# Sixteen experts' marks made in two parts: the first four experts' before the gather, the others' after the first expert's gate and up

## What was changed

The table of indices is laid out, copied and compared in two parts: the columns of experts 0 to 3 (128 of 512) first, those of experts 4 to 15 (384) later; the table of gates stays whole. The copies now use banks 6 and 7. On TensorE only the first part's copy stands before the gather; the other two copies stand after the first expert's gate and up, ahead of the turning of its hidden rows. On VectorE the other marks and the gates times the marks stand after the first expert's product of gate and up.

```diff
@@ -94,6 +94,9 @@
 GROUP = 4
 NGROUP = NEXP // GROUP
 ROWS = GROUP * CAP
+
+
+SPREADS = ((0, 0, GROUP, 6), (0, GROUP, NEXP, 7), (1, 0, NEXP, 6))
 
 
 
@@ -821,11 +824,15 @@
             fill(ins, name)
             rest_ada(3)
             rest_columns(3)
-            for i in range(2):
-                pe.wait_ge(S_("spread_ready"), 2 * l + i + 1)
-                name = ("spread", l, i)
-                ps = take(pe, name, (4, 0)[i])
-                ins = mm(ps[:, :], ones[0:NEXP, :], spread[:, i, :, :].rearrange("e a b -> e (a b)"),
+
+            def spread_out(part):
+
+                pe.wait_ge(S_("spread_ready"), 3 * l + part + 1)
+                name = ("spread", l, part)
+                what, first, end, bank = SPREADS[part]
+                ps = take(pe, name, bank)
+                ins = mm(ps[:, first * CAP:end * CAP], ones[0:NEXP, :],
+                         spread[:, what, first:end, :].rearrange("e a b -> e (a b)"),
                          start=True, stop=True)
                 fill(ins, name)
 
@@ -835,6 +842,8 @@
                     for t in range(NT):
                         xs_ready(t)
                     freed(pe, ("spread", l, 0))
+                elif (g, half) == (1, 0):
+                    freed(pe, ("spread", l, 1))
                 name = ("xe", l, g, half)
                 ps = take(pe, name, 4 + half)
                 for k in range(4):
@@ -848,7 +857,7 @@
             def turn_gates(g, half):
 
                 if (g, half) == (0, 0):
-                    freed(pe, ("spread", l, 1))
+                    freed(pe, ("spread", l, 2))
                 name = ("gt", l, g, half)
                 ps = take(pe, name, 4 + half)
                 for k in range(2):
@@ -1085,11 +1094,15 @@
                 elif (l, e) == (1, 14):
                     ctx_turn_k()
 
+            spread_out(0)
             for half in range(2):
                 gather(0, half)
             for e in range(NEXP):
                 g, i = divmod(e, GROUP)
                 gate_and_up(e)
+                if e == 0:
+                    for part in (1, 2):
+                        spread_out(part)
                 for part in range(2):
                     if i == 0 and g:
                         scatter(g - 1, part)
@@ -2150,18 +2163,32 @@
                     tick(replace(b, top[:, part], a, -1.0))
             step(copy(topf[:, :], topi[:, :]))
             delta = K("delta")[0:NEXP, :].unsqueeze(2).broadcast_to([NEXP, NEXP, CAP])
-            for i, what in enumerate((topf, top)):
-                tt(spread[:, i, :, :], what[:, :].unsqueeze(1).broadcast_to([NEXP, NEXP, CAP]),
-                   delta, ALU.mult).then_inc(S_("spread_ready"), 1)
-
-            name = ("spread", l, 0)
-            ps = full(dve, name)
-            for t in range(NT):
-                ins = ts(onehot[:, t, :], ps[:, :], K("token")[:, t:t + 1], None, ALU.is_equal)
-                if t == 0:
-                    tick(ins)
-            free(ins, name)
-            freed(dve, name)
+
+            def spread_rows(part):
+
+                what, first, end, _ = SPREADS[part]
+                src = (topf, top)[what]
+                tt(spread[:, what, first:end, :],
+                   src[:, :].unsqueeze(1).broadcast_to([NEXP, end - first, CAP]),
+                   delta[:, first:end, :], ALU.mult).then_inc(S_("spread_ready"), 1)
+
+            def marks_of(part):
+
+                _, first, end, _ = SPREADS[part]
+                cols_ = slice(first * CAP, end * CAP)
+                name = ("spread", l, part)
+                ps = full(dve, name)
+                for t in range(NT):
+                    ins = ts(onehot[:, t, cols_], ps[:, cols_], K("token")[:, t:t + 1], None,
+                             ALU.is_equal)
+                    if t == 0:
+                        tick(ins)
+                free(ins, name)
+
+            spread_rows(0)
+            spread_rows(1)
+            marks_of(0)
+            spread_rows(2)
             gain2 = C("norm2_g", KC * l, KC).unsqueeze(2).broadcast_to([P, KC, ROWS])
 
             def gathered(g, half):
@@ -2174,18 +2201,21 @@
 
             for half in range(2):
                 gathered(0, half)
-            name = ("spread", l, 1)
-            ps = full(dve, name)
-            for t in range(NT):
-                marks = onehot[:, t, :].rearrange("p (g i s) -> p g i s", g=NGROUP, i=GROUP)
-                gates = ps[:, :].rearrange("p (g i s) -> p g i s", g=NGROUP, i=GROUP)
-                tick(tt(gated[:, t, :, 0:GROUP, :], marks, gates, ALU.mult))
-                ins = tt(gated[:, t, :, GROUP:, :], marks[:, :, 0:GROUP - 1, :],
-                         gates[:, :, 0:GROUP - 1, :], ALU.mult)
-                if t == 0:
-                    tick(ins)
-            free(ins, name)
-
+
+            def gates_of():
+
+                freed(dve, ("spread", l, 1))
+                name = ("spread", l, 2)
+                ps = full(dve, name)
+                for t in range(NT):
+                    marks = onehot[:, t, :].rearrange("p (g i s) -> p g i s", g=NGROUP, i=GROUP)
+                    gates = ps[:, :].rearrange("p (g i s) -> p g i s", g=NGROUP, i=GROUP)
+                    tick(tt(gated[:, t, :, 0:GROUP, :], marks, gates, ALU.mult))
+                    ins = tt(gated[:, t, :, GROUP:, :], marks[:, :, 0:GROUP - 1, :],
+                             gates[:, :, 0:GROUP - 1, :], ALU.mult)
+                    if t == 0:
+                        tick(ins)
+                free(ins, name)
             def add_sums(g, t):
 
                 for half in range(2):
@@ -2291,6 +2321,9 @@
                 dve.wait_ge(S_("silu_g_ready"), l * NEXP + e + 1)
                 ps = full(dve, name)
                 free(tt(hidE[:, :], silu_g[:, :], ps[:, 256:512], ALU.mult), name)
+                if e == 0:
+                    marks_of(1)
+                    gates_of()
                 for part in range(2):
                     if i == 0 and g:
                         add_sums(g - 1, part)
```

## The program it belongs to

```python
def expert_choice_ffn(xn, w_router, w_gate, w_up, w_down):
    b, s, d = xn.shape                       # 1, 256, 1024
    cap = CAPACITY_FACTOR * s // N_EXPERTS   # 32
    affinity = jax.nn.softmax((xn @ w_router).astype(jnp.float32), axis=-1)
    gate, idx = lax.top_k(jnp.swapaxes(affinity, 1, 2), cap)
    xe = jax.vmap(lambda xb, ib: xb[ib])(xn, idx)
    hid = (jax.nn.silu(jnp.einsum('becd,edf->becf', xe, w_gate))
           * jnp.einsum('becd,edf->becf', xe, w_up))
    ye = jnp.einsum('becf,efd->becd', hid, w_down) * gate[..., None].astype(xn.dtype)
    return jax.vmap(lambda yb, ib: jnp.zeros((s, d), yb.dtype).at[ib.reshape(-1)].add(yb.reshape(-1, d)))(ye, idx)
```

## The kernel as it stood

| what | value |
|---|---|
| time, median of 3 runs | 2026.95 us (2026.68 to 2028.16) |
| the profiled execution, its own time | 2026.49 us |
| its span | 2024.2 us |
| mean granted TensorE clock | 0.926 |
| busy: PE / PEld / DVE / ACT / POOL | 1709.6 / 1131.5 / 789.5 / 523.8 / 37.7 us |
| DMA, all queues | 629.11 MB, mean 311 GB/s over the span |
| chain that ended last | PE 61%, DMA 29%, ACT 4%, DVE 4% |
| in that chain, waits on the load of `w_up` | 14% of the span |
| gate and up matmuls (L879) | 280.7 us busy, 135.8 us idle before them, 135.4 of it until `w_up` landed |

### Its profile

How to read it: one execution, slowest core, us unless ns; L and a number is a source line. 1 busy time by engine, 2 the same in 40 slices (tenths; PEclk the granted TensorE clock), 3 DMA queues, 4 the chain that set the end, 5 groups by cost and what they waited for, 6 DMA issues and landing times.

```text
span 2024.2 us, 26064 instructions
## 1 busy us (share of the span) xinstructions
PE 1709.6 (84%) x10876; PEld 1131.5 (56%) x10876; DVE 789.5 (39%) x1179; ACT 523.8 (26%) x794; POOL 37.7 (2%) x42
## 2 busy tenths in 40 slices
PE   7999776689888679998669788867679999998998
PEld 6877433245344249776235443523259995557897
DVE  6594311211111045964111011120167775546776
ACT  5633111100000037342100000021153442444433
POOL 0000000000000000000000000000020000000000
PEclk9999888799999889998889989977989999998999
DMA  8469799999999975688999999999935544613541
GB/s 303 173 248 371 306 427 423 427 420 423 421 427 420 427 310 190 227 296 329 381 422 425 421 423 421 425 429 422 416 120 178 195 176 156 249 37 132 206 167 61
DMA packets 124976, 629.11 MB, mean 311 GB/s; under 512 B 5072, under 2 KB 7376, under 8 KB 99920
## 3 DMA queue, kind: packets, MB, share of 16 engines
q1 hardware_dynamic: 122320, 618.10, 76.0%
q0 software_dynamic: 2272, 9.44, 1.2%
q10 hardware_dynamic: 288, 0.18, 0.0%
HBM read 624.56 MB, written 3.15 MB: 310 GB/s over the span
## 4 chain that ended last, share of the span: by engine, by line
PE 61%; DMA 29%; ACT 4%; DVE 4%; issue 1%; SPq 0%; POOL 0%; ACTq 0%; DVEq 0%
DMA ring<-in_w_up 14%; PE bank L527 9%; PE bank L528 9%; PE bank L529 9%; PE bank L879 7%; DMA ring<-in_w_mlp_in 7%; PE bank L1009 6%; PE bank L1027 5%; DMA ring<-in_w_mlp_out 4%; DMA ring<-in_w_down 2%; PE bank L1218 2%; PE bank L540 2%; PE bank L1330 1%; PE bank L683 1%; ACT w_high L435 1%
## 5 line engine op out<-in xcount | busy, mean ns | idle before, releaser
L879 PE MATMUL bank<-ring,xeT 128*32 128x512 f32 x1984 | 280.7, 714 | 135.8 <-DMA ring<-in_w_up 135.4
L879 PEld LDWEIGHTS bank<-ring,xeT 128*32 128x32 f32 x1984 | 71.9, 122 | 330.2 <-issue 329.9
L435 ACT ACTIVATE silu_g<-bank 128x256 f32<-128x256 f32 x32 | 12.3, 383 | 738.3 <-PE bank L879 738.3
L435 DVE TENSOR_TENSOR hid_e<-silu_g,bank 128x256 f32<-128x256 f32 x32 | 13.5, 421 | 404.1 <-ACT silu_g L435 404.1
L2381 DVE TENSOR_TENSOR w_low<-ring,w_high 128x1024 fp32r<-128x1024 f32 x128 | 152.4, 1223 | 10.7 <-ACT w_high L1709 5.8
L527 PE MATMUL bank<-x_high,w_high 128*128 128x256 f32 x512 | 146.2, 285 | 11.0 <-DVE x_low L435 5.9
L914 PE MATMUL bank<-ring,hid_T 128*32 128x256 f32 x2048 | 126.4, 393 | 31.7 <-DMA ring<-in_w_down 24.4
L1709 ACT ACTIVATE w_high<-ring 128x1024 fp32r<-128x1024 f32 x128 | 128.0, 1051 | 85.0 <-PE bank L529 85.0
L1009 PE MATMUL bank<-ctx_xT,ring 128*128 128x256 f32 x512 | 128.0, 417 | 25.2 <-DMA ring<-in_w_mlp_in 25.2
L528 PE MATMUL bank<-x_low,w_high 128*128 128x256 f32 x512 | 145.8, 285 | 0.0
L529 PE MATMUL bank<-x_high,w_low 128*128 128x256 f32 x512 | 145.7, 284 | 0.0
(11 more groups left out here) (279 smaller groups left out, 2542.9 us busy)
## 6 DMA issues: line engine op xcount, KB each, us to landing
ring<-in_w_down SPq DMA_DIRECT2D x64, 2048.0 KB, 24.3
ring<-in_w_gate SPq DMA_DIRECT2D x62, 2048.0 KB, 19.3
ring<-in_w_up SPq DMA_DIRECT2D x62, 2048.0 KB, 22.6
ring<-in_w_ada SPq DMA_DIRECT2D x24, 2048.0 KB, 8.6
ring<-in_w_mlp_in SPq DMA_DIRECT2D x24, 2048.0 KB, 10.5
ring<-in_w_mlp_out SPq DMA_DIRECT2D x24, 2048.0 KB, 8.1
ring<-in_w_in SPq DMA_DIRECT2D x16, 2048.0 KB, 8.2
ring<-in_w_out SPq DMA_DIRECT2D x4, 2048.0 KB, 7.7
```

Source lines behind the costliest of these rows:

```text
L435: self.ins, self.mine = op(*args, **kw), "none"
L879: ins = mm(ps[32 * j:32 * j + 32, :], xeT[:, g % 2, c, i * CAP:(i + 1) * CAP], w[:, :, k, j, :, :], start=c == 0, stop=c == KC - 1, skip_g ...
```

## Measured

About level: a run takes 0.2% less time than it did.

| what | before | after |
|---|---|---|
| time, median of 22 runs each | 2028.13 us (2024.53 to 2031.26) | 2023.92 us (2019.72 to 2027.57) |
| ratio after / before | | 0.998, 95% interval 0.9974 to 0.9986 |
| span of the profiled execution | 2024.2 us | 2021.3 us |
| gate and up matmuls: busy / idle before them | 280.7 / 135.8 us | 282.5 / 133.1 us |

A forecast was written before the change was run, and what follows sets the result against it. Bound: the chain from index table to first gate and up, while the weight queue stands still. A cut of 2.5 us less 0.2 for the clock, twice 2.3, gives 4.5 us off: 2022.5 us, range 2021.0 to 2025.6.

The forecast's parts named there:

- Where the limit lies: Index table to first gate and up: one chain, not DMA or arithmetic, limits; its saving should move the whole layer.
- The cut of the chain up to the gather, 2.5 us a layer: Index table's start to gather: 4.64 us becomes 2.1 with smaller table, copy and marks, 2.5 less in each layer.
- the 0.35 it was worked out from: First marks on VectorE: two operations on 128 columns of a bank, at 0.35 us each, take 0.74 instead of 1.54.
- estimated at 0.28 and 0.55: Laying out indices: 0.28 us for the first 128 columns; about 0.55 for the others, hidden behind the copy.
- The gather, taken as 0.2 us longer a layer because the clock would rise later: Gather: with less work ahead the clock may rise later in it, taking 0.2 us a layer off the gain.
- The work put behind gate and up, counted as nothing: After first gate and up: 3.9 us fall into idle VectorE time; late copies cost TensorE about 1.5 us; counted nothing.
- the half of 1.5 us that was said: Two late copies on TensorE: about 1.5 us, half of it in its wait for the hidden rows.
- The strongest way to slower: Gather and first gate-and-up step: clock stays low, 3.2 us lost a layer, 2033 us; chance of slower 0.06.

## Afterwards

### Why the prediction was right, and where it missed

The main cause of the measured 4.2 us (ratio 0.998, 0.9974 to 0.9986): the weight queue stands still until the first expert's gate and up are done, and the chain that leads there, from the indices to the gather, became 2.9 us shorter in each of the two layers. From the index cast, with which VectorE turns the found indices into floats, to the first load issued after gate and up it takes 19.0 us before and 16.1 after. Forecast were 4.5 us off 2026.95, so 2022.5 us; measured were 4.2 us off 2028.13, so 2023.92.

- **Where the limit lies** (the chain ahead of the first gate and up, and not DMA or arithmetic): right. With the first four experts' marks made eight times over, which put about 5.4 us into that chain in each layer, the kernel took 2034.69 us, 10.8 more than the change, while the first load was issued 12.6 us later in all.
- **The cut of the chain up to the gather, 2.5 us a layer**: right in size. From the start of the index table to the gather it took 4.64 us before, 2.15 in layer 0 and 1.96 in layer 1 after (there the copy ran at the high clock, in 0.48 instead of 0.79 us). The marks took 0.74 us as forecast, though twice the 0.35 it was worked out from is 0.70. The laying out of the first table and of the other indices took 0.86 us together, estimated at 0.28 and 0.55. The Trainium skill, "VectorE: DVE Perf Modes", section "The TRN2 errata", gives (N + 151) / 0.96 ns for an addition of two tensors of 32-bit floats with N elements a partition. These are multiplications; an estimate by the same formula is 0.29 and 0.56, 0.85 together, and the trace agrees.
- **Both halves are needed.** Not said clearly in the prediction, and worth more than its sum: marks on VectorE and copies on TensorE are two queues side by side ahead of the gather. With the indices split and nothing deferred, TensorE was still copying when the marks were done, and the kernel took 2030.09 us, no gain (ratio 1.0003). With the gates deferred and the indices whole, TensorE waited 1.83 us for the marks: 2028.01 us, no gain (ratio 0.9998).
- **The gather, taken as 0.2 us longer a layer because the clock would rise later**: wrong in sign. In layer 0 the granted clock rose to its high level, 2.4 GHz, about 3.0 us into the gather where it had been 3.7 to 3.9, and the gathers took 5.18 to 5.43 us in the six layers of three traces, against 5.65 and 5.56 before. Before the change the copies ahead of the gather, 3.8 us at 1.2 GHz, had not brought the rise nearer. Why it came earlier with less work ahead of it is not shown. This step gave 0.1 to 0.4 us a layer on the good side, so the first load came 5.9 us earlier in two layers (5.7 on average of three traces) and not 4.5. The Trainium skill, "TensorE: Matmul & The Clock Gate", section "What you observe", says that the moment of the rise differs from run to run, and puts it at 500 ns either way. Here it differed by more: in the kernel whose late copies stood behind the down matmuls the rise came about 6.1 us into the gather of layer 0, which made the same gather 6.73 us long, against 5.25 in layer 1.
- **The work put behind gate and up, counted as nothing**: wrong for TensorE, though small. The other marks and the gates (1.27 and 2.59 us on VectorE) fell into idle time, as said. The copies delayed the turning of the hidden rows by 0.67 us (from 0.90 to 1.57 us after the first load's issue), near the half of 1.5 us that was said. Missed was that the clock falls behind them: the first expert's down matmuls, which multiply its hidden rows with the down weights, took 5.35 us instead of 3.66 in all six layers traced. In layer 0 the stretch from that first load to the last load of gate weights became 0.8 to 0.9 us longer, and it did not where the down matmuls kept 3.66 us. With the copies put behind the down matmuls they took 3.66 us again and the kernel 2024.27 us, the same within 0.4 us; but in that kernel's trace the first loads came 1.5 us later in all than in the change, so the equal times do not show that the slow down matmuls are free.
- **The strongest way to slower** (the clock stays low through the gather and the first step of gate and up): did not come. From the start of gate and up to the next load's issue it took 7.6 us in every trace, with a granted clock of 1.00 in layer 0 before and after.

The nearness of the sum was lucky in part: 1.2 to 1.4 us more than forecast were gained up to that first load, and about as much was lost or not seen behind it. By the traces 5.7 us at the load less 0.9 lost behind it in layer 0 are 4.8, inside the interval; in layer 1 the traces do not tell a gain from a loss. The rest, about 0.6 us, stays open. One trace of the kernel before is little to go by: from its last load of gate weights to the end it took 597.0 us, the shortest of eight traces, the others 597.3 to 600.7, with the same work.

### What to carry to other kernels

Where a load queue stands still until one step ends, count the chain ahead of that step engine by engine. Here the work ahead of it had to be cut on VectorE and on TensorE both; with one of them alone nothing was gained. Ask which part of a table the first consumer needs, make that alone, and put the rest into the idle time just behind the release. To see where a gain of a few microseconds arises in a long program, compare traces from a common event (here the cast) to the event that releases the next stage, not by their spans; what becomes of it in the time, only medians of many runs tell.

### What the runs showed of the hardware

- The same work ahead of the change's place differed by up to 3.9 us between executions: the index cast of layer 0 came at 218.98 to 222.92 us in eight traces. In the first trace of the change a wait for a load was 1.65 us at about 130 us, where the kernel before had 0.82, and the stretch from 128 to 136 us then had a granted clock of 0.79 instead of 1.00. The 0.8 us of longer waiting became 2.4 us by the end of that stretch, as the clock was low behind it.
- In layer 0 before the change TensorE was busy with copies for 3.73 of 3.8 us and then with the gather for 3.7 us more, all at a granted 0.50, until the clock rose; after the change it had 0.8 us of copies and a pause of 1.03 us ahead of the gather, and the clock rose about 3.0 us into it. Two copies ahead of down were followed by a fall of the clock in all six layers of the change, but not in the two layers of the kernel with the eightfold marks, where down took 3.66 us. What decides between the two was not tried.
